# A smaller window for the weight loads at the end of the stream

### What is the reference?

```python
def swiglu_ffn(x, w_gate_up, w_down):
    g, u = jnp.split(x @ w_gate_up, 2, axis=-1)
    return (jax.nn.silu(g) * u) @ w_down

def reference(x, ...):
    y = swa_sink_attention(x, a_w_in[0], a_sinks[0], a_w_out[0])
    x = layer_norm(DEEPNORM_ALPHA * x + y, ln_g[0, 0], ln_b[0, 0])
    x = layer_norm(DEEPNORM_ALPHA * x + swiglu_ffn(x, ffn_w_gate_up[0], ffn_w_down[0]), ln_g[0, 1], ln_b[0, 1])
    return x
```

### What was edited?

The limit on what may be on its way becomes a function of the load. It stays 8 MB (8 x 2048 columns) up to the last 12 MB. Two double loads then go at 4 MB. The four pieces in front of the last chunk's are loaded in two halves of 0.5 MB each, with 2.5 MB for the first two pieces (10 x 512 columns) and 2 MB for the other two. The last chunk's three segments have 1.75, 1.5 and 1.25 MB. The first segment goes in four pieces instead of two. The second half of a halved piece has a semaphore of its own, and TensorE waits for both halves before it uses the piece.

```diff
-END_BLOCKS = (2, 1, 2)
-
-SINGLES = 4
-
-Load = namedtuple("Load", "first count")
+END_BLOCKS = (1, 1, 2)
+
+HALVED = 4
+
+Load = namedtuple("Load", "first count at cols")
...
-    near_end = len(stream) - sum(p.kind == "e" for p in stream) - SINGLES
+    end = len(stream) - sum(p.kind == "e" for p in stream)
     while i < len(stream):
-        count = 1 if i >= near_end else 2
-        loads.append(Load(i, count))
-        i += count
+        if i < end - HALVED:
+            loads.append(Load(i, 2, 0, 2 * PIECE_COLS))
+            i += 2
+        elif i < end:
+            for part in range(2):
+                loads.append(Load(i, 1, part * PIECE_COLS // 2, PIECE_COLS // 2))
+            i += 1
+        else:
+            loads.append(Load(i, 1, 0, stream[i].cols))
+            i += 1
...
-    IN_FLIGHT = 8 * PIECE_COLS
+    def in_flight(n):
+
+        load = LOADS[n]
+        piece = STREAM[load.first]
+        if piece.kind == "e":
+            return (7 * BANK, 6 * BANK, 5 * BANK)[piece.chunk]
+        if load.first >= FIRST_HALVED + HALVES // 2:
+            return 8 * BANK
+        if load.first >= FIRST_HALVED:
+            return 10 * BANK
+        return 8 * PIECE_COLS if load.first < FIRST_HALVED - 4 else 4 * PIECE_COLS
...
-        return min(m for m in range(-1, n) if AT[n + 1] - AT[m + 1] <= IN_FLIGHT)
+        return min(m for m in range(-1, n) if AT[n + 1] - AT[m + 1] <= in_flight(n))
...
                 if landed_before(n) >= 0:
-                    place, count = ARRIVED[landed_before(n)]
-                    sp.wait_ge(raw_in[place], count)
-                at = load.first % RAW * PIECE_COLS
-                sp.dma_start(ring[:, at:at + AT[n + 1] - AT[n]], source(n)).then_inc(raw_in[load.first % RAW], 16)
+                    landed, count = landing(landed_before(n))
+                    sp.wait_ge(landed, count)
+                at = load.first % RAW * PIECE_COLS + load.at
+                sp.dma_start(ring[:, at:at + load.cols], source(n)).then_inc(landing(n)[0], FULL)
...
-                if i == LOADS[LOAD_OF[i]].first:
-                    place, count = ARRIVED[LOAD_OF[i]]
-                    pe.wait_ge(raw_in[place], count)
+                for n, load in enumerate(LOADS):
+                    if load.first == i:
+                        landed, count = landing(n)
+                        pe.wait_ge(landed, count)
```

More of the change, by code:

```diff
@@ L97, in trunk_rows @@
     LOADS = loads_of(STREAM)
-    LOAD_OF = [n for n, load in enumerate(LOADS) for _ in range(load.count)]
+    FULL, HALVES = 16, HALVED
+    FIRST_HALVED = len(STREAM) - sum(p.kind == "e" for p in STREAM) - HALVES
     ARRIVED = {}
@@ L102, in trunk_rows @@
     for n, load in enumerate(LOADS):
-        uses[load.first % RAW] += 16
-        ARRIVED[n] = (load.first % RAW, uses[load.first % RAW])
-    IN_FLIGHT = 8 * PIECE_COLS
+        if load.at == 0:
+            uses[load.first % RAW] += FULL
+            ARRIVED[n] = (load.first % RAW, uses[load.first % RAW])
+    def in_flight(n):
[8 more added lines that the diff above has]
+        return 8 * PIECE_COLS if load.first < FIRST_HALVED - 4 else 4 * PIECE_COLS
     FIRST = (Segment(0, 0, BANK), Segment(1, BANK, BANK))
@@ L124, in trunk_rows @@
     for load in LOADS:
-        AT.append(AT[-1] + sum(STREAM[load.first + b].cols for b in range(load.count)))
+        AT.append(AT[-1] + load.cols)
     def landed_before(n):
-        return min(m for m in range(-1, n) if AT[n + 1] - AT[m + 1] <= IN_FLIGHT)
+        return min(m for m in range(-1, n) if AT[n + 1] - AT[m + 1] <= in_flight(n))
     def source(n):
@@ L202, in trunk_rows @@
         raw_in = [sem(f"raw_in{s}") for s in range(RAW)]
+        second_half_in = [sem(f"second_half_in{k}") for k in range(HALVES)]
         head_in = sem("head_in")
@@ L266, in half, with landing @@
             return lanes(h, T)
+        def landing(n):
+            if LOADS[n].at:
+                return second_half_in[LOADS[n].first - FIRST_HALVED], FULL
+            place, count = ARRIVED[n]
+            return raw_in[place], count
         @block.sync
```

### What did one profiled run look like?

One profiled execution on the slowest core, in us unless ns is written; L12 is line 12 of the kernel. 1 busy time (PEld: TensorE's weight loads), 2 busy tenths in 40 slices (PEclk: granted clock), 3 DMA queues, 4 the chain that ended last, 5 costly groups with the idle time before them and its releaser, 6 DMA issues.

```text
span 533.2 us, 4188 instructions; the slowest of 8 cores (530.6 to 533.2 us)
## 1 busy us (share of the span) xinstructions
PE 401.0 (75%) x1824; PEld 148.1 (28%) x1824; DVE 35.9 (7%) x115; ACT 32.2 (6%) x81; POOL 23.8 (4%) x42
## 2 busy tenths in 40 slices
PE   5799989995787675767667777667766775767686
PEld 1343434532222331322212223213212222222231
DVE  2001232304000000000000000000000000000003
ACT  0000222210010000000000000000000000000010
POOL 6820000000000000000000000000000000000000
PEclk9999989998988999898988888888899989898987
DMA  8999999999999999999999999999999999999993
GB/s 240 342 338 347 342 344 342 340 345 340 343 344 340 345 345 344 345 344 342 348 345 345 339 348 344 347 343 339 348 340 349 344 344 344 340 347 347 337 332 119
DMA packets 13993, 178.66 MB, mean 335 GB/s; under 512 B 1556, under 2 KB 1812, under 8 KB 3096
## 3 DMA queue, kind: packets, MB, share of 16 engines
q1 hardware_dynamic: 13824, 178.32, 97.1%
q10 hardware_dynamic: 152, 0.08, 0.1%
HBM read 177.87 MB, written 0.52 MB: 335 GB/s over the span
## 4 chain that ended last, share of the span: by engine, by line
DMA 96%; PE 2%; DVE 1%; SPq 1%; issue 0%; DVEq 0%
DMA raw<-in_w_rows 96%; PE ps L605 1%; PE ps L617 1%; SPq L283 0%; DVE y_row L551 0%; DVE y_row L538 0%; PE ps L705 0%; DVEq L135 0%; SPq L271 0%; SPq L270 0%; DVE stats L483 0%; DVE meanvar L486 0%; SPq L281 0%; DVE stats L472 0%; DVE rstd L492 0%
## 5 line engine op out<-in xcount | busy, mean ns | idle before, releaser
L595 PE MATMUL ps<-raw,x1t 128*64 128x512 f32 x704 | 186.6, 678 | 80.7 <-DMA raw<-in_w_rows 79.9
L595 PEld LDWEIGHTS ps<-raw,x1t 128*64 128x64 f32 x704 | 55.0, 153 | 203.8 <-issue 114.2
L605 PE MATMUL ps<-raw,hm 128*64 128x384 f32 (+2 forms) x480 | 81.0, 482 | 29.5 <-DMA raw<-in_w_rows 29.5
L605 PEld LDWEIGHTS ps<-raw,hm 128*64 128x64 f32 x480 | 34.1, 143 | 81.9 <-issue 65.6
L605 PE MATMUL ps<-raw,o_cols 128*64 128x512 f32 x128 | 30.0, 599 | 2.5 <-DMA raw<-in_w_rows 2.5
L595 PE MATMUL ps<-raw,head 128*64 128x512 f32 x128 | 30.8, 623 | 0.0
L516 DVE TENSOR_TENSOR hm<-sg,ps 128x256 f32<-128x256 f32 x11 | 4.6, 421 | 371.7 <-ACT sg L379 371.7
L372 ACT ACTIVATE gu_rows<-ps 128x512 f32<-128x512 f32 x11 | 6.6, 597 | 323.4 <-PE ps L595 323.4
L580 PE MATMUL ps<-raw 128*128 128x512 f32 x32 | 17.5, 697 | 6.4 <-DMA raw<-in_w_rows 6.4
L312 POOL TENSOR_SCALAR bias<-head 64x192 f32<-64x192 f32 x32 | 21.9, 684 | 6.2 <-DMA head<-in_head 3.6
L605 PEld LDWEIGHTS ps<-raw,o_cols 128*64 128x64 f32 x128 | 8.9, 136 | 18.7 <-issue 15.5
(11 more groups left out here) (77 smaller groups left out, 106.8 us busy)
## 6 DMA issues: line engine op xcount, KB each, us to landing
raw<-in_w_rows SPq DMA_DIRECT2D x80, 2048.0 KB, 24.4
raw<-in_w_rows SPq DMA_DIRECT2D x4, 1024.0 KB, 22.6
raw<-in_w_rows SPq DMA_DIRECT2D x4, 512.0 KB, 21.6
raw<-in_w_rows SPq DMA_DIRECT2D x2, 768.0 KB, 21.5
raw<-in_x_halo SPq DMA_DIRECT2D x1, 1024.0 KB, 9.1
head<-in_head SPq DMA_DIRECT2D x1, 632.0 KB, 5.5
raw<-in_w_rows SPq DMA_DIRECT2D x2, 256.0 KB, 21.3
out_rows<-y_row SPq DMA_DIRECT2D x1, 256.0 KB, 2.1
```

Of the source, the lines that this page charges most:

```text
L595: step = nc.tensor.matmul(ps[half(h), bank, :], lhs(piece.part, b), slot[:, columns(2 * b + h)], start=first, stop=last)
L605: step = nc.tensor.matmul(ps[half(h), bank, 0:width], lhs, slot[:, cols], start=first, stop=last)
```

### How fast was the old version?

| | before |
|---|---|
| time, median of 3 | 544.95 us |
| span of the profiled execution, slowest core | 533.2 us |
| spans of the 8 cores | 530.6 to 533.2 us |
| PE busy | 401.0 us (75%) |
| DVE / ACT busy | 35.9 / 32.2 us |
| HBM read | 177.87 MB, mean 335 GB/s over the span |
| double loads of 2048 KB, issue to landing | 24.4 us, median of 80 |
| loads of 256 KB at the end, issue to landing | 21.3 us |

### What did the forecast say?

The prediction took the kernel's end to be bound by the weight stream (DMA); a gain of 1.0 us, half of 2.1 us, less 0.1 us for waits, gave 544.0 us, with a range of 542.2 to 546.6 us.

### Did it help?

The edit cost 1.3% of the run time.

The changed kernel takes 551.78 us (median of 4 runs, 551.12 to 554.51) against 545.1 us for the kernel before in the same comparison: 6.7 us more, a ratio of 1.0126 with a 95% interval of 1.0105 to 1.0147. It is slower by 1.3%.

What follows compares the result with a forecast made beforehand.

Steps and rivals of the forecast that it cites:

- The end of the kernel is set by the weight stream: Whole kernel: waits are DMA for 96% of the span, so only the end of the stream can give time back.
- The tail could be evened out: Stream end from 521.9 us: holding back engines that run ahead lands the last load earlier, 2.1 us at most, 1.0 counted.
- A straggler gains only some 5%: From 520 to 525 us: 363 GB/s at full share against 344 before, so an engine is mostly limited by itself.
- one half of the gain: Stream end: half of the 2.1 us, 1.0 us, counted, depending on whether held-back engines leave bandwidth to slow ones.
- Small limits could cost: Last 5 MB: window too small for issue to landing, 2 to 3 us lost, 547.0 us; slower by over 0.3%: chance 0.24.
- a wait of 0.6 us per load: Last loads, in the slower case: each waits 0.6 us or more, as up to 3.6 us may be latency.
- Behind a landing at least 1 MB stays on its way: Under the small limits: at least 1 MB is still in flight after each landing, 3.0 us at 344 GB/s.
- Smaller loads are off the path: Added small issues, about 0.35 us each, lie off the path; no byte is moved away.
- 0.1 us for all waits: Cost term of the sum: 0.1 us for waits, set against the gain of 1.0 us.

### Why was the prediction wrong?

The main cause of the measured outcome: the smaller limits on what may be on its way let the DMA engines run short of queued loads at the end of a kernel that is bound by its weight stream. With every smaller load in place and the limit left at 8 MB, the kernel took 0.57 us more than before; with the smaller limits as well it took 6.6 us more. Worked out from the packets of the traces (mean of eight cores), the last 12 MB took 39.5 us with the limit kept at 4 MB to the end, and the engines were idle for 1.9 us of it. In the changed kernel they took 44.2 us, idle for 4.6 us. Idle engines make 2.7 us of that difference, and engines that were busy for longer with the same packets 2.0 us; the slowest core, by which the time goes, lost more than the mean.

The 6.6 us fall into four parts. Each number in them is the time of a kernel less that of the unchanged kernel in the same comparison. The parts add up to 6.6 us by construction, as they are steps along one way from the unchanged to the changed kernel.

| part | how it is worked out | us |
|---|---|---|
| the drain at the step from loads of 2 MB to small limits | changed kernel +6.60; with 1 MB loads at the step +3.41 | 3.2 |
| limits of 1.75, 1.5 and 1.25 MB in the last chunk | small limits there alone +3.13; 4 MB to the end +0.62 | 2.5 |
| limits of 2.5 and 2 MB for the half loads | +3.41 less +3.13 | 0.3 |
| half loads, finer first segment | all the smaller loads, 4 MB to the end +0.62 | 0.6 |

Taken the other way, giving the last chunk 4 MB saved 3.2 us of the changed kernel's loss (6.60 less 3.38), and the step keeps what is left of 3.38 less 0.62 and 0.3, 2.5 us. So either main part is 2.5 to 3.2 us. The intervals are some 0.8 us to either side for one kernel with smaller limits, and so about 1 us for a difference; they do not tell the two parts apart, nor the 0.3 us from nothing.

Point by point:

- **The end of the kernel is set by the weight stream.** Right: the chain is 97% DMA in the changed kernel, and every difference found is one of bandwidth.
- **The tail could be evened out, for at most 2.1 us, and half of it would come.** This term of the sum, a gain of 1.0 us, failed as well: none of it reached the time. The evening-out itself did take place. In the last 5 us before the last weights were in, the DMA engines were idle for 2.5 us before and for 1.0 us in the changed kernel (mean of eight cores). In the kernel with small limits only ahead of the last chunk the last 4 MB even took 12.9 us, where they took 14.9 us before; but the 4 MB ahead of them took 16.3 us instead of 12.4 us, and the kernel was 3.38 us slower. What evens the tail cost more than it gave. With 4 MB to the end, where nothing drains, the tail was a little shorter, and the kernel took 0.62 us more than before.
- **"A straggler gains only some 5%", from 363 against 344 GB/s at full share.** This reading sets packets of different sizes side by side. In the kernel before, a packet of 4 KB took 194 ns while 13 or more of the core's engines were busy and 159 to 168 ns while fewer were; one of 2 KB took 91 and 84 to 86 ns. So an engine did go faster when others had stopped, by more than 5% for 4 KB. The prediction's choice of one half of the gain followed from neither figure.
- **Small limits could cost, named as the other side, 547.0 us.** The right sign and the right kind of cause, put behind the wrong forecast. For the last 5 MB it had 2 to 3 us; the last chunk's limits cost 2.5 us, with 4 MB of bytes. Even so this case was some 4.6 us short of the measured loss, as it had no drain in it. It put the cost on a wait of 0.6 us per load. The trace shows single gaps and, for the rest, busy engines with more long packets: 217 ns instead of 190 ns for 4 KB in the mean.
- **"Behind a landing at least 1 MB stays on its way."** This is the step that failed, and the largest part of the loss went with it. It looked at the last loads alone, and even there the kernel's rule leaves only 0.75 MB at two places: ahead of the first load under the 1.5 MB limit and ahead of the very last load. Where the limit falls from 4 to 2.5 MB, the unit that has to land is 2 MB, larger than the room that the next limit leaves beside a new load. With a load of 2 MB and one of 0.5 MB on their way, nothing can be issued until the 2 MB are in to the last byte, and then at most 0.5 MB is left: 1.5 us of streaming at 344 GB/s. From 512 to 516 us the changed kernel moved 90 and 109 GB/s, 2.8 us of streaming lost. With loads of 1 MB there, and not one limit changed, the loss fell from 6.60 to 3.41 us.
- **Smaller loads are off the path.** Off by a little: 0.57 us with all of them in and the limit at 8 MB. The prediction counted 0.1 us for all waits, these and those of the smaller limits; the runs showed 6.6 us for them together. Whether the loads themselves or the finer waits of TensorE cost it was not tried.

Two more readings were at hand in the diff and on the page of before. A limit has to be read together with the size of the loads that are on their way when it first holds, not only with those that it was written for. And the kernel before keeps its engines at a busy share of 0.96 to 1.02 until the last 4 us of the stream: there were 2 us to win at most by evening out the tail, and about 35 us of full streaming (12 MB at 344 GB/s) that smaller limits put at risk.

One link stays open: why packets take longer in the mean with less behind them. The Trainium skill (DMA: Bandwidth & Descriptors, "Two DMAs through the same engine are not ordered") states that descriptors in one queue of an engine start in order but are pipelined. An engine whose queue is short would have fewer to overlap. The traces do not bear this out as a slowing of every packet: the median of 4 KB is 159 ns under every limit, and in the last 2 us of the stream before, with the least behind them, packets of 4 KB took 159 ns and those of 2 KB 84 ns. What makes the minority of long packets longer was not tried.

### What carries over to other kernels?

When a limit on outstanding transfers shrinks, compute what is left at the moment of each landing that the issuer waits for: what was on its way, less the load that has to land, which only counts as landed as a whole. Here 0.5 MB, 1.5 us of streaming, was left and the engines drained; make the old loads smaller before lowering the limit. And before evening out a tail, set what can be won there (2 us here) against the stretch on which the means for it acts (12 MB, some 35 us). Whether an engine goes faster once others have stopped is read from packets of one size: here 194 ns and 159 to 168 ns for 4 KB.

### What did the runs show of the hardware?

- A queue of 4 MB streams as well as one of 8 MB on this kernel (534.29 and 534.24 us). A queue of 1.25 to 1.75 MB over the last 4 MB does not (2.5 us lost), though it holds 3.8 to 5.3 us of streaming at 344 GB/s, and loads of 256 KB land in it in 3.0 to 4.3 us (medians of the eight cores, small limits in the last chunk alone).
- A busy share near 1 is no proof of full rate. From 518 to 520 us the changed kernel's engines were busy at a share of 1.05 and moved 256 GB/s, against 337 GB/s at a share of 1.02 in the kernel before (515 to 520 us). The difference is in the packets: of 4 KB, 268 and 200 ns in the mean.
- The time of a packet is mostly one fixed figure with a tail of long ones: 84, 121 and 159 ns are the medians for 2, 3 and 4 KB under every limit tried, and the mean for 4 KB near the end of the stream lies between 190 and 220 ns.
- The rate of the stream as a whole differed between comparisons by some 2%. From 100 to 450 us the changed kernel moved 335 to 340 GB/s where the kernel before took 545 us, and 342 to 345 GB/s where it took 534 us; the loss from the change was the same in both, 6.7 and 6.6 us.
